# First weight block and x tile loaded alone and in eighths, matmuls on a constant ahead of them; last tile's LayerNorm moved between engines

**Profile.** One profiled execution on the slowest core, in us unless ns is written; L12 is line 12 of the kernel. 1 busy time (PEld: TensorE's weight loads), 2 busy tenths in 40 slices (PEclk: granted clock), 3 DMA queues, 4 the chain that ended last, 5 costly groups with the idle time before them and its releaser, 6 DMA issues.

```text
span 2407.3 us, 39689 instructions; the slowest of 8 cores (2389.8 to 2407.3 us)
## 1 busy us (share of the span) xinstructions
PE 2281.7 (95%) x14037; PEld 1133.9 (47%) x14288; DVE 1251.1 (52%) x1830; ACT 965.1 (40%) x1262; POOL 438.5 (18%) x547
## 2 busy tenths in 40 slices
PE   5999989999998988899999999999999999999997
PEld 2555545555554543344444444444444444444443
DVE  1777757676776775733533533623623623621514
ACT  4766756665566763341231232222223223211210
POOL 0111111011101332211311411411411310300210
PEclk9999999999999999999999999999999999999999
DMA  8676997888757778654654664664674574464451
GB/s 230 92 100 120 146 159 134 130 146 159 152 155 191 185 264 252 218 185 152 229 200 166 201 216 160 210 228 153 201 234 169 183 244 142 168 213 152 153 173 66
DMA packets 117363, 423.01 MB, mean 176 GB/s; under 512 B 9760, under 2 KB 42656, under 8 KB 87968
## 3 DMA queue, kind: packets, MB, share of 16 engines
q1 hardware_dynamic: 101296, 368.70, 47.7%
q0 software_dynamic: 15872, 51.74, 15.7%
HBM read 430.20 MB, written 70.58 MB: 208 GB/s over the span
## 4 chain that ended last, share of the span: by engine, by line
PE 84%; DMA 5%; DVE 4%; issue 3%; ACT 3%; POOL 0%; SPq 0%; DVEq 0%; ACTq 0%; POOLq 0%
PE pst L447 83%; DMA ys<-sb_y_19_61 2%; DMA sb_stg_20_62<-xt 1%; PE pst L459 1%; DMA sb_stg_20_62<-w 1%; DVE sb_R_70_112 L492 1%; ACT L474 1%; DVE sb_u_15_57 L492 1%; DVE sb_R_50_92 L492 0%; ACT sb_F_26_68 L474 0%; DMA sb_W_12_54<-w2b 0%; ACT sb_rs_43_85 L474 0%; DVE sb_Qp_71 L492 0%; DVE sb_u_14_56 L492 0%; ACT sb_osq_78 L474 0%
## 5 line engine op out<-in xcount | busy, mean ns | idle before, releaser
L447 PE MATMUL pst<-sb_W_12_54,sb_xT_55 128*128 128x512 bf16 (+1 forms) x742 | 151.4, 352 | 28.1 <-ACT sb_xT_55 L573 25.0
L474 ACT ACT_TABLE_LOAD x121 | 155.2, 1283 | 24.8 <-DVE sb_q_76_118 L483 12.8
L447 PE MATMUL pst<-sb_xT_55,sb_W_8_50 128*128 128x512 bf16 x550 | 128.5, 384 | 11.8 <-DVE sb_v_75 L500 4.5
L447 PE MATMUL pst<-sb_W_9_51,sb_xT_55 128*128 128x256 bf16 (+1 forms) x756 | 120.4, 308 | 4.6 <-ACT sb_og_32_74 L474 1.9
L447 PE MATMUL pst<-sb_xT_55,sb_W_10_52 128*128 128x512 bf16 x512 | 119.7, 383 | 4.1 <-ACT sb_y_19_61 L504 1.7
L447 PEld LDWEIGHTS pst<-sb_W_12_54,sb_xT_55 128*128 128x128 bf16 x768 | 75.0, 100 | 89.0 <-issue 34.0
L447 PE MATMUL pst<-sb_hT_93,sb_W_12_54 128*128 128x512 bf16 x501 | 113.0, 379 | 2.0 <-ACT sb_hT_93 L504 1.4
L447 PE MATMUL pst<-sb_hT_93,sb_W_10_52 128*128 128x512 bf16 x502 | 112.6, 379 | 0.5
L447 PE MATMUL pst<-sb_hT_93,sb_W_72_114 128*128 128x512 bf16 x499 | 112.4, 379 | 0.7
L447 PE MATMUL pst<-sb_hT_93,sb_W_8_50 128*128 128x512 bf16 x468 | 107.7, 385 | 2.4 <-ACT sb_hT_93 L504 1.9
L951 POOL TENSOR_TENSOR sb_st_78_120<-sb_st_78_120,sb_cst_43 128x1 f32<-128x1 f32 x16 | 8.9, 554 | 549.8 <-DVE sb_st_78_120 L488 549.8
(11 more groups left out here) (317 smaller groups left out, 4525.8 us busy)
## 6 DMA issues: line engine op xcount, KB each, us to landing
sb_W_8_50<-w2b SPq DMA_DIRECT2D x36, 1024.0 KB, 6.4
sb_W_12_54<-w2b SPq DMA_DIRECT2D x36, 1024.0 KB, 6.2
sb_W_9_51<-w2b SPq DMA_DIRECT2D x36, 1024.0 KB, 6.6
sb_W_10_52<-w2b SPq DMA_DIRECT2D x34, 1024.0 KB, 6.0
sb_W_71_113<-w2b SPq DMA_DIRECT2D x34, 1024.0 KB, 6.3
sb_W_72_114<-w2b SPq DMA_DIRECT2D x32, 1024.0 KB, 6.4
w2b<-w POOLq DMA_DIRECT2D x54, 512.0 KB, 10.7
sb_T_16_58<-tabb SPq DMA_DIRECT2D x32, 632.0 KB, 7.3
```

What stands on the lines that cost most here:

```text
L447: i = e.matmul(o, lhsT=l, rhs=r, start=s0, stop=s1)
L474: P.add("act", lambda e: e.activation(out=out, in_=in_, func=func, **kw), ks(in_, scale, bias) + list(er), (ks(out) if wkeys is None else ...
```

**Old kernel.**

| | us |
|---|---|
| median of 3 runs | 2410.17 |
| lowest and highest | 2408.89, 2837.37 |
| span of the profiled execution, slowest core (core 6) | 2407.3 |
| spans of the 8 cores | 2389.8 to 2407.3 |
| TensorE busy on it | 2281.7 (95%) |
| DVE, ACT, POOL busy | 1251.1, 965.1, 438.5 |

**Task.**

```python
proj = h @ w_in[l]
q_in, f_logit, i_in, o_gate, glu_v, glu_g, gate_a, gate_b = jnp.split(proj, IN_SPLITS, axis=-1)
f = lb + (1.0 - lb) * jax.nn.sigmoid(f_logit.astype(jnp.float32))
...
u = glu_v * jax.nn.sigmoid(glu_g)
u = causal_depthwise_conv(u, conv_w[l], conv_b[l])
...
h = layer_norm(DEEPNORM_ALPHA * h + mixed @ w_out[l], ln1_g[l], ln1_b[l])
gu = h @ w_ffn_in[l]
...
h = layer_norm(DEEPNORM_ALPHA * h + ffn, ln2_g[l], ln2_b[l])
```

**Patch.**

- `stage` gets an engine for each block. W8 and tile 0 of xT are loaded in eighths ahead of everything else, W8 cast by DVE and xT by ACT; cst and pp come behind them. W0 in quarters and W1 in quarters are cast by DVE, xT tile 1 in halves by DVE, and tile 2 of xT is now staged the same way (into stg1, cast by DVE) and no longer loaded by POOL. stg3 moves from the place of F to that of the second u buffer.
- 40 matmuls of ones128 with itself (128 x 128) stand at the head of TensorE's list.
- The first four GLU units are woven by eighths.
- identB is loaded behind GLU unit 3, `tabb` is made behind GLU unit 10 in step 1, the first two T loads wait for GLU unit 20, the first weight chunks of POOL for GLU unit 8.
- The lower bound of the forget gate is written with tanh in place of the sigmoid.
- In the last tile the rows tb 0 to 2 take the POOL way of LayerNorm; tb 3 takes the DVE way in column halves of 512, each half stored by a DMA of its own.

```diff
@@ -34,6 +34,7 @@
 TAILN = 1
 TBIAS = 0
 NW1 = 12
+NWARM = 40
 NW2 = 27
 PP_N = 48
 CST_N = 132
@@ -318,7 +319,8 @@
         yst = [A.at(f"y{i}", yo + i * 2048, [128, 4, 128], F32) for i in range(2)]
         fo = pos[0]
         stg = [A.at("stg0", ro + 32768, [128, 8, 512], F32), A.at("stg1", ro + 49152, [128, 8, 512], F32),
-               A.at("stg2", wo + 2 * 8192, [128, 8, 512], F32), A.at("stg3", fo, [128, 8, 512], F32)]
+               A.at("stg2", wo + 2 * 8192, [128, 8, 512], F32),
+               A.at("stg3", uo + 256 * UW * 2, [128, 8, 512], F32)]
         F = [A.at(f"F{i}", take(4096), [128, 2, TS], F32) for i in range(4)]
         K3 = A.at("K3", take(4096), [128, 2, 8, 2, 64], BF16)
         Qp = A.at("Qp", take(2048), [128, 2, TS], BF16)
@@ -559,42 +561,42 @@
             dma("pool", slots[i][:, 2 * k:2 * k + 2, :].rearrange("p a b -> p (a b)"), w1_d[b, :, k * 1024:(k + 1) * 1024],
                 f"w{i}{k}", rd=[] if gate is None else [gate], nbytes=1 << 19)
 
-        ssem = [f"v{i}" for i in range(7)] + [f"o{i}_{j}" for i in range(2) for j in range(4)] + ["R0", "R1"]
+        ssem = ([f"v{i}" for i in range(7)] + [f"o{i}_{j}" for i in range(2) for j in range(4)] + ["R0", "R1"] +
+                [f"t{i}" for i in range(14)])
 
         def stage(items, n):
 
             w = 8 // n
             for k in range(n):
-                for dst, src, a in items:
+                for dst, src, a, eng in items:
                     st = stg[a][:, k * w:(k + 1) * w, :].rearrange("p a b -> p (a b)")
                     dma("sp", st, src[:, k * w * 512:(k + 1) * w * 512], ssem.pop(0), nbytes=w * 190000)
                     out = dst[:, k * w:(k + 1) * w, :].rearrange("p a b -> p (a b)")
-                    fv = lambda e, out=out, st=st: e.tensor_copy(out=out, in_=st)
-                    fa = lambda e, out=out, st=st: e.activation(out=out, in_=st, func=AF.Copy)
-                    P.add("dve", fv, ks(st), ks(out),
-                          alts={"act": (fa, 0.2 + w * 512 / 1200.0), "dve": (fv, 0.17 + w * 512 / 1000.0)})
-
+                    cp(out, st, eng)
+
+        memset(ones128[:], 1.0 / 128.0, eng="dve")
+        warm = pst[:, 3584:3712]
+        mmg([(warm, ones128[:], ones128[:], True, True) for _ in range(NWARM)])
+        stage([(slots[SLOT1[8]], w1_d[8], 0, "dve"), (xT[:, 0], xt_d[0].rearrange("p a b -> p (a b)"), 1, "act")], 8)
         dma("sp", cst[:], cst_d, "c0", nbytes=400000)
         dma("sp", pp[:], pp_d, "c1", nbytes=20000)
-        stage([(slots[SLOT1[8]], w1_d[8], 0), (xT[:, 0], xt_d[0].rearrange("p a b -> p (a b)"), 1)], 4)
-        stage([(slots[SLOT1[0]], w1_d[0], 2)], 4)
-        stage([(slots[SLOT1[1]], w1_d[1], 3)], 2)
-        stage([(xT[:, 1], xt_d[1].rearrange("p a b -> p (a b)"), 0)], 2)
-        dma("pool", identB[:], id_d, "c3", nbytes=65536)
-        dma("pool", tabb_d, tab_d, "tb", rd=[("u", 0, 3)], wr=["tabb"], nbytes=1200000)
-        memset(ones128[:], 1.0 / 128.0, eng="dve")
+        stage([(slots[SLOT1[0]], w1_d[0], 2, "dve")], 4)
+        stage([(slots[SLOT1[1]], w1_d[1], 3, "dve")], 4)
+        stage([(xT[:, 1], xt_d[1].rearrange("p a b -> p (a b)"), 0, "dve")], 2)
+        stage([(xT[:, 2], xt_d[2].rearrange("p a b -> p (a b)"), 1, "dve")], 2)
         memset(ones1024[:], 1.0 / 1024.0, eng="dve")
         for a, b in ((20, 4), (44, 2), (44, 1)):
             tt_(pp[:, 44:44 + b], pp[:, a:a + b], pp[:, a + b:a + 2 * b], ALU.add)
         memset(smask[:], 1.0, eng="dve")
         memset(smask[:, 0:TS:64], 0.0, eng="dve")
         for i in range(2):
-            P.add("dve", lambda e, i=i: e.memset(ub[i][:, :, 0:2], 0.0), [], [("u", i, "z")], dur=0.9)
+            P.add("dve", lambda e, i=i: e.memset(ub[i][:, :, 0:2], 0.0), [],
+                  [("u", i, "z")] + (ks(stg[3][:]) if i else []), dur=0.9)
         tt_(lbt[:, 3, :], lbp[:, 0, :], lbp[:, 1, :], ALU.subtract)
-        act(lbt[:, 0, :], lbt[:, 3, :], AF.Sigmoid)
-        ts_(lbt[:, 1, :], lbt[:, 0, :], -0.5, 0.5, ALU.mult, ALU.add)
-        ts_(lbt[:, 2, :], lbt[:, 0, :], 0.5, -0.5, ALU.mult, ALU.add)
-        ts_(lbt[:, 3, :], lbt[:, 0, :], 0.5, 0.5, ALU.mult, ALU.add)
+        act(lbt[:, 0, :], lbt[:, 3, :], AF.Tanh, scale=0.5)
+        ts_(lbt[:, 1, :], lbt[:, 0, :], -0.25, 0.25, ALU.mult, ALU.add)
+        ts_(lbt[:, 2, :], lbt[:, 0, :], 0.25, -0.25, ALU.mult, ALU.add)
+        ts_(lbt[:, 3, :], lbt[:, 0, :], 0.25, 0.75, ALU.mult, ALU.add)
 
 
         glu_done = [0]
@@ -609,9 +611,9 @@
                 if blk == 0:
                     first.extend([newps("c"), newps("c"), newps("h")])
                     first[2:] = [first[2][:, 0:512], first[2][:, 512:1024]]
-                    for kq in range(4):
+                    for kc in range(8):
                         mmg([(first[b], xT[:, 0, kc, b * 128:b * 128 + 128], W[:, kc, :],
-                              kc == 0, kc == 7) for b in range(4) for kc in (2 * kq, 2 * kq + 1)])
+                              kc == 0, kc == 7) for b in range(4)])
                 ps = first[blk]
                 sg = rot("sg", sg1)
                 act(sg[:], ps[:, 256:512], AF.Tanh, scale=0.5)
@@ -626,7 +628,8 @@
             mmg([(ps, xT[:, blk // 4, kc, blk % 4 * 128:blk % 4 * 128 + 128], W[:, kc, :], kc == 0, kc == 7) for kc in range(8)])
             sg = rot("sg", sg1)
             act(sg[:], ps[:, 256:512], AF.Tanh, scale=0.5)
-            stt(ub[par][:, :, 2 + blk], sg[:], 1.0, ps[:, 0:256], ALU.add, ALU.mult, wkeys=[("u", par, blk)])
+            stt(ub[par][:, :, 2 + blk], sg[:], 1.0, ps[:, 0:256], ALU.add, ALU.mult, wkeys=[("u", par, blk)],
+                er=[("u", par, "z")])
             relps("c", ps)
             glu_done[0] = q * NBLK + blk + 1
 
@@ -634,7 +637,7 @@
             G = q * CG + g
             T = Tt[G % 2]
             src = bass.AP(tabb_h, G * CG * TW, [[1, 128], [1, CG * TW]])
-            dma("sp", T[:], src, f"T{G % 2}", rd=["tabb"], nbytes=460000)
+            dma("sp", T[:], src, f"T{G % 2}", rd=["tabb"] + ([("u", 0, 20)] if G < 2 else []), nbytes=460000)
 
         def conv_unit(q, g):
             G = q * CG + g
@@ -835,7 +838,7 @@
             assert ok or not force, b
             if ok:
                 w1q.pop(0)
-                w1chunk(b, k, ("step", step_no[0] - 2))
+                w1chunk(b, k, ("step", step_no[0] - 2) if step_no[0] > 1 else ("u", 0, 8))
             return ok
 
         def w1_flush(b):
@@ -850,7 +853,7 @@
         def c_units(n):
             while done[0] < min(n, NUNIT):
                 d = done[0]
-                if 4 <= d < NBLK - 4 and d % 2 == 0:
+                if 8 <= d < NBLK - 4 and d % 2 == 0:
                     xload(d // 4 + 1, d % 4 // 2, 2, ("u", 0, d - 4))
                 P.bias = CBIAS if d > 3 else 0
                 next(ct)
@@ -858,6 +861,7 @@
                 done[0] += 1
 
         c_units(4)
+        dma("pool", identB[:], id_d, "c3", rd=[("u", 0, 3)], nbytes=65536)
 
         free["a"] = [6, 7, 0, 1, 2, 3, 4, 5]
         w2seq = [0, 4] * 4 + [0, 4, 2, 1] * 2 + [5, 6, 2, 1, 0, 4] * 64
@@ -939,7 +943,7 @@
                     tt_(mixed[:, j, :], g_[0], g_[1], ALU.add)
                 yield
 
-        def layer_norm(R, tb, gi, eps, pool=False):
+        def layer_norm(R, tb, gi, eps, pool=False, halves=None):
             st_ = stt_[tb]
             rk = R[:, tb, :]
             for q in range(2):
@@ -956,6 +960,12 @@
                 act(rk, rk, AF.Identity, scale=rstd, bias=nb)
                 tt_(rk, rk, lnt[:, gi, :], ALU.mult, eng="pool")
                 tt_(rk, rk, lnt[:, gi + 1, :], ALU.add, eng="pool")
+            elif halves:
+                for h in range(2):
+                    c = slice(h * 512, (h + 1) * 512)
+                    stt(R[:, tb, c], R[:, tb, c], mean, lnt[:, gi, c], ALU.subtract, ALU.mult)
+                    stt(R[:, tb, c], R[:, tb, c], rstd, lnt[:, gi + 1, c], ALU.mult, ALU.add)
+                    halves(c)
             else:
                 stt(rk, rk, mean, lnt[:, gi, :], ALU.subtract, ALU.mult)
                 stt(rk, rk, rstd, lnt[:, gi + 1, :], ALU.mult, ALU.add)
@@ -1013,9 +1023,14 @@
                     stt(r, r, ALPHA, ps, ALU.mult, ALU.add)
                     relps("a", ps)
                     if nb == 1:
-                        layer_norm(R, tb, 2, LN_EPS, i < NST - 1)
-                        dma("sp", out_d[i * TS + tb * 128:i * TS + (tb + 1) * 128, :], R[:, tb, :], f"o{i % 2}_{tb}",
-                            nbytes=1 << 19)
+                        def store(c, n=1 << 18):
+                            dma("sp", out_d[i * TS + tb * 128:i * TS + (tb + 1) * 128, c], R[:, tb, c], f"o{i % 2}_{tb}",
+                                nbytes=n)
+                        if i == NST - 1 and tb == 3:
+                            layer_norm(R, tb, 2, LN_EPS, halves=store)
+                        else:
+                            layer_norm(R, tb, 2, LN_EPS, True)
+                            store(slice(0, D), 1 << 19)
```

(2 more changed lines are left out.)

**Effect.** The edit saved 0.62% of the run time.

After: 2401.26 us median (2390.82 to 2833.19, 20 runs); before, beside it: 2412.96 us (2406.40 to 2837.37, 20 runs). The ratio is 0.9938, 95% interval 0.9923 to 0.9954: some 15 us less. The result lies inside the range (2394 to 2414) and within 2%, but the gain is three times the 4.8 us forecast. The profiled execution's slowest core is now core 4 with a span of 2392.8 us against 2407.3; over the 8 cores the mean span went from 2399.0 to 2382.2. That execution is one of the quicker ones of its kernel: over 16 executions the mean span goes from 2381.5 to 2390.6 and is 2385.7 on average. What is read from the one profile can so be some 3 us too favourable.

The account below looks back on a forecast made before the run. TensorE was taken as busy nearly throughout, with 54 us idle at the start and 14 at the end to address. Span 2407.3 - 7.9 (start) + 3.1 (end) = 2402.5, plus 2.9 around it: 2405.4 us; range 2394 to 2414.

Parts of the forecast that it names:

- (a): Start, loading W8 and xT0: landed at 23.5 instead of 26.1 us, of which 1.7 us for transfers moved away.
- early landing: Rival at the start: tab alone caused the slow first 14 us, all lands 4 us earlier, 2401.4 us; chance 0.20.
- the upper end of the start: Largest gain allowed at the start, 15 us: 11 if neither SP's nor DVE's order were in the way, and (a)'s 4.
- (b): Start, supply of W0 and W1: 334 GB/s thanks to the gates, W0 landed at 29.8, W1 at 36.1 us.
- The fit: Slow-supply side (chance 0.12): 2.0 us plus bytes over 436 GB/s per transfer; sixteen of 256 KB would take 42 us.
- (c): Start, SP's order: xT2's first half goes before xT1's second, so xT1 is complete at 45.6, not 42.4 us.
- (d): Start, DVE's order: xT2's second cast stands ahead of GLU 4's product, which GLU 6 needs.
- (e): Start, TensorE: waits for xT1's second half until 47.1; GLU 6 at 52.2 instead of 60.1, a gain of 7.9 us.
- (f): Items costed at nothing: moved tabb, T loads, cst and pp, the tanh form, and stg3's move.
- The end: Last tile's LayerNorm: pow of tb 3 queues behind POOL's long operations, 8 us after TensorE's end; costs 3.1 us.
- The step that failed: Middle, 200 to 1100 us: the recomputed schedule changes the 72 us of TensorE idle by some 3 us either way.
- given back in the middle: Rival: waits near 340 us on DVE copies and ys stores take all 7.9 us of the start, 2413.3 us; chance 0.13.

Follow-up runs that it names:

- xt2_start: start_only with both xT2 halves held until W8's last eighth is cast, so SP issues xT1 first: ratio 1.0039 to the kernel before.
- tail_only: The kernel before with only the last tile's new LayerNorm and store: ratio 1.0015, 3.6 us slower.
- list 1: Schedule order of the middle in the kernel before, tail_only and loads_only: 844.2 to 848.2 us from first RMS product (end of step 0) to part two's start.
- list 2: Schedule order of the middle in the changed kernel, start_only and three variants: 834.5 to 840.5 us from first RMS product to part two's start.
- list 3: Schedule order of the middle in s_tab and a start_only variant with POOL's first weight chunks ungated: 831.4 and 835.4 us from first RMS product to part two's start.
- list 5: Schedule order of the middle in xt2_start: 859.1 us from first RMS product to part two's start.
- the two moves of the copies: The kernel before with only POOL's w2b copies near 340 us moved, in a pile or spread: ratios 1.0054 and 0.9995.
- s_tab: start_only with tab converted at the start again, as in the kernel before: ratio 0.9950 to the kernel before.
- start_only: The changed kernel with the last tile's LayerNorm and store as before: 2386.15 us, ratio 0.9910 to the kernel before.
- the two remedies for the end: Changed kernel with the last tile's pow and scalar operation ahead of POOL's pairs; the second also gives tb 1 to DVE: both 0.9929 to the kernel before.
- loads_only: start_only with identB, tab, T loads and POOL's first weight chunks gated as before: no ratio, mean span 8.9 us above the kernel before.

**Why the prediction was right, and where it was not.**

**Sign and range** were right, and both ends' mechanisms were seen. The size of the whole was not: 4.8 us forecast, some 15 measured. By its steps:

(a) W8 and xT0: 23.5 forecast from core 6, 22.39 on core 4; over the 8 cores the last cast of xT0 went from 24.9 to 21.0, 3.9 us earlier where 2.6 were forecast. I set the effect of tab near its lower end because the slow rate outlasted its landing on core 6 (9.4); on core 4 it landed at 11.8. The rates with it (156 to 216 GB/s on core 4) and without (237 to 274) show that it makes a large part of the slow stretch, though the 334 of that rival ("early landing") never came. It was half right. Its sum (2401.4), and the upper end of the start, count the 1.7 us of (a) twice; the 2394 of the range counts them once.

(b) The supply: W1's last cast was due to be done at 36.9 and was at 39.3 (38.43 plus 0.89; 38.2 over the 8 cores); the rate was 307 GB/s, not 334. The point that the gates make the rate was right and too cautiously priced: without them the start is 16.9 us later (103.3 against 86.4). The fit that the prediction took from the Trainium skill, "DMA: Bandwidth & Descriptors", stands there in the section "Anatomy of one DMA — SWDGE (gpsimd) path" and is for transfers issued from GpSimd (POOL), while these go out from SP. The trace does not bear it out for them: the sixteen eighths had all landed by 19.8 to 22.3 us on the eight cores, not after 42.

(c), (d) The orders on SP and DVE came out as worked out: the casts done at 48.6 and 52.0 (47.1 and 50.2 forecast), the product behind them.

(e) "It then waits for xT1's second half": TensorE waited 0.34 us (0.15 to 1.08 on the eight cores). W1 came later and og ran at the lower level, so v ended at 48.65, when the cast was done too. "GLU 6 starts at 52.2" was wrong as well: the list had put 24 projection matmuls (52.23, 5.34 us) between GLU 5 and GLU 6, so GLU 6 came at 57.4 and nothing stood idle for the product. So GLU 6, the mark that the forecast priced, moved by only 2.7 us (60.1 to 57.4); the end of the step, which has the same work before it in both kernels, moved by 10.0 for 7.9 forecast. That the two sizes are near is in part luck, since the wait and the mark behind the 7.9 were wrong. xt2_start shows that the order of (c) and (d) costs nothing that its mark can tell (86.7 against 86.4).

(f) The moved transfers cost next to nothing where they went, as forecast: until the end of part one TensorE waits for a T tile on two of the changed kernel's cores, 1.3 and 5.7 us. The constant matmuls were worth 0 to 1 us.

**The end**: 3.1 forecast, 3.85 in the trace, 3.6 in tail_only. pow3 at 8 us was exact (7.97). The smaller last store gave the 0.5 taken for it: the rest of the span behind DVE's end went from 6.6 to 6.0.

**The step that failed** is one sentence of the sum: "the schedule is computed anew, and the 72 us idle there can come out some 3 us either way". Measured: minus 10.8 in the profiled execution, some 7 to 9 by all executions. Across five lists the stretch between the marks goes from 831.4 to 859.1 us, while kernels with one unedited list stay within 4 to 6 us of each other (list 1 844.2 to 848.2, list 2 834.5 to 840.5, list 3 831.4 and 835.4). The rival "given back in the middle" saw the right rows and gave them the wrong sign, and moving the copies, the remedy that it suggests, does not help. As far as these five lists show, the uncertainty of that term was some minus 15 to plus 13 us, larger than both edges together. The three terms that the prediction did work out come to 10.0 - 0.7 - 3.85 + 0.6 = 6.05 us less, near the 4.8 forecast; the draw added the rest. That sign and range held was in part the luck of that draw: xt2_start, the same start on list 5 and even with the old end, took 2419 to 2428 us, more than before and outside the range.

The whole sum, with measured terms: 10.0 + 10.8 - 0.7 - 3.85 + 0.6 = 16.85, for 16.8 in the profiled mean span.

**What stays open**: which property of list 2 spares TensorE the 5 us (8 on core 6) from 300 to 420, and where the rest of the middle's gain arises. The DMA shares are alike, the two moves of the copies did not bring it, and no run exchanged part of a list. Nor is that stretch the whole matter: s_tab has the shortest middle (831.4) although TensorE is busy 3 us less there than in start_only. The lowest ratio is that of start_only, new start and old end: 2386.15 us, 0.9910, under the changed kernel by less than the 2% that count.

**What to carry to other kernels.**

When a schedule is computed from the program, an edit at one place is two changes: the edit, and a new order everywhere behind it. Compare the two lists before pricing anything, give the new order a term of its own as large as the spread between orders, and judge the edit itself on a mark right behind it, not on the total. Loads that are brought forward only pay if the other transfers are taken out of their way: here the loads alone lost 5.8 us, the gates alone won 3.9, and together they won 11.

**What the runs showed of the hardware that I had not expected.**

DVE and POOL hold each other up at the LayerNorm's operations: four DVE operations on 128x512 f32 with two SBUF tensors took 3.13 us alone (747 to 752 ns each) and 7.00 beside two POOL tensor operations of 128x1024 (2740, 2631, 740 and 751 ns); POOL's pair took 5.08 instead of 4.8. A DVE operation here either runs at its full pace or waits for most of a POOL operation. The Trainium skill, "SBUF — State Buffer", section "Who interferes with whom", states it so: a DVE instruction with two SBUF inputs contends with a GpSimd instruction that reads SBUF, and the two do not share but block. The trace agrees (740 ns beside 2740), and it was this rule that the two remedies for the end lacked.

The conversion of tab, 316.5 KB, took 11.0 us to land in loads_only and held all loads beside it at 156 GB/s for 8 us, where up to 274 went through without it. Its bytes alone would be 1.2 us at that rate (an estimate); it cost the start 4.9. Why it takes so long no run shows.
